# Three weight buffers instead of four for the fast projections, with their loads and half-sums placed elsewhere

**Profiler page.** One profiled execution on the slowest core, in us unless ns is written; L12 is line 12 of the kernel. 1 busy time (PEld: TensorE's weight loads), 2 busy tenths in 40 slices (PEclk: granted clock), 3 DMA queues, 4 the chain that ended last, 5 costly groups with the idle time before them and its releaser, 6 DMA issues.

```text
span 1345.7 us, 19124 instructions
## 1 busy us (share of the span) xinstructions
PE 1308.6 (97%) x7279; PEld 922.0 (69%) x7294; DVE 707.6 (53%) x1532; ACT 276.9 (21%) x582; POOL 59.0 (4%) x60
## 2 busy tenths in 40 slices
PE   8999999999999999999889999999999999999997
PEld 6888888888899888888785788854333433343332
DVE  4652389998426776733668686244323333332332
ACT  2311133220204000100344432034111211112112
POOL 0002112000000111100000000000000000000001
PEclk9999999999999999999999999999999999999999
DMA  7345333343447888787335138569999999999995
GB/s 270 126 152 161 105 126 125 127 144 125 162 151 266 318 306 301 229 259 242 126 126 188 64 117 351 221 237 408 415 428 427 427 428 428 427 428 427 426 422 218
DMA packets 122224, 350.99 MB, mean 261 GB/s; under 512 B 4768, under 2 KB 66464, under 8 KB 108704
## 3 DMA queue, kind: packets, MB, share of 16 engines
q1 hardware_dynamic: 120528, 348.68, 67.9%
q10 hardware_dynamic: 1616, 1.20, 0.3%
HBM read 348.82 MB, written 1.05 MB: 260 GB/s over the span
## 4 chain that ended last, share of the span: by engine, by line
PE 81%; DVE 8%; DMA 5%; ACT 3%; issue 2%; DVEq 1%; POOLq 0%; POOL 0%; ACTq 0%
PE bank L839 34%; PE bank L1329 22%; PE bank L1123 6%; PE bank L891 5%; DMA arena<-in_w_gate 5%; PE bank L1301 3%; PE bank L1419 3%; DVE arena L2022 2%; PE bank L1149 2%; DVE scratch L2036 1%; PE bank L1087 1%; ACT scratch L1690 1%; PE bank L1075 1%; PE bank L911 0%; DVE stat L2093 0%
## 5 line engine op out<-in xcount | busy, mean ns | idle before, releaser
L839 PE MATMUL bank<-hT,dense 128*128 128x256 f32 x1792 | 390.5, 380 | 0.8 <-ACT hT L1520 0.8
L839 PEld LDWEIGHTS bank<-hT,dense 128*128 128x128 f32 x1792 | 339.3, 190 | 50.5 <-issue 4.9
L1329 PE MATMUL bank<-arena,scratch 128*64 128x512 f32 x864 | 228.0, 597 | 5.8 <-DMA arena<-in_w_gate 3.3
L1329 PEld LDWEIGHTS bank<-arena,scratch 128*64 128x64 f32 x864 | 70.9, 137 | 130.4 <-issue 118.0
L839 PE MATMUL bank<-arena,dense 128*128 128x256 f32 x704 | 153.7, 380 | 0.4 <-DVE arena L2098 0.4
L839 PEld LDWEIGHTS bank<-arena,dense 128*128 128x128 f32 x704 | 133.3, 190 | 20.0 <-issue 2.0
L2022 DVE SCALAR_TENSOR_TENSOR arena<-arena,par 128x256 f32<-128x256 f32 x240 | 97.8, 489 | 0.0
L2593 DVE TENSOR_TENSOR scratch<-scratch,bank 128x512 f32<-128x512 f32 x64 | 41.2, 685 | 91.5 <-PE bank L1419 90.0
L1329 PE MATMUL bank<-arena,hT 128*64 128x512 f32 x336 | 78.0, 595 | 0.7 <-ACT hT L1808 0.7
L1123 PE MATMUL bank<-region,dense 128*128 128x256 f32 x352 | 76.1, 379 | 0.0
L2611 DVE SCALAR_TENSOR_TENSOR resid<-bank,lamp,resid 128x512 f32<-128x512 f32 x32 | 24.0, 750 | 94.3 <-PE bank L1329 94.3
(11 more groups left out here) (385 smaller groups left out, 1393.9 us busy)
## 6 DMA issues: line engine op xcount, KB each, us to landing
arena<-in_w_gate SPq DMA_DIRECT2D x21, 2048.0 KB, 22.7
arena<-in_w_up SPq DMA_DIRECT2D x20, 2048.0 KB, 21.6
dense<-in_w_in SPq DMA_DIRECT2D x17, 2048.0 KB, 8.1
arena<-in_w_down SPq DMA_DIRECT2D x17, 2048.0 KB, 25.0
arena<-in_w_ada SPq DMA_DIRECT2D x12, 2048.0 KB, 8.2
dense<-in_w_ffn_up SPq DMA_DIRECT2D x22, 1024.0 KB, 7.4
dense<-in_w_down SPq DMA_DIRECT2D x8, 2048.0 KB, 28.9
arena<-in_w_up SPq DMA_DIRECT2D x14, 1024.0 KB, 22.6
```

The costliest lines, as they stand in the source:

```text
L839: last = mm(dst, chunk(k, m), src[:, k, :], start=k == 0, stop=k == k_n - 1)
L1329: last = mm(dst[e * CAP:(e + 1) * CAP, :], tokens(k, e), w[e][:, k, :], start=k == 0, stop=k == k_n - 1)
```

**Old kernel.**

- median of 3 runs: 1347.54 us (1347.38 to 1348.15)
- the profiled execution: 1347.54 us, span 1345.7 us
- TensorE matmul busy: 1308.6 us, 97% of the span
- VectorE busy: 707.6 us, 53%
- ScalarE busy: 276.9 us, 21%
- 565 to 641 us (down projection): TensorE busy 76.00 of 76.00 us, DMA 244 GB/s
- 659 to 716 us (`qk`): TensorE 52.85 of 57.00 us, VectorE 38.25 us, DMA 92 GB/s
- 743 to 821 us (attention and `gate2`): TensorE 73.23 of 78.00 us, VectorE 58.85 us, DMA 121 GB/s
- 950 to 1050 us (experts): TensorE 99.31 of 100.00 us, DMA 426 GB/s

**Reference program.**

```python
# end of the first block
...
    u = causal_dwconv(h @ w_up, dw_w, dw_b)
    gate, val = jnp.split(u, 2, axis=-1)
    return (jax.nn.silu(gate) * val) @ w_down
# second block
    mod = c_act @ w_ada[l] + b_ada[l]
    h = rmsnorm(x, norm1_g[l]) * (1.0 + sc1[:, None, :]) + sh1[:, None, :]
    proj = h @ w_in[l]
    q_m, k_m, v_m, q_d, k_d, v_d, gate_m, gate_d = jnp.split(proj, IN_SPLITS, axis=-1)
...
    merged = jax.nn.sigmoid(gate_m) * y_m + jax.nn.sigmoid(gate_d) * y_d
    x = x + g1[:, None, :] * (merged @ w_out[l])
...
    y_ffn = hierarchical_moe(h2, w_group[l], b_group[l], w_expert[l], b_expert[l],
                             w_gate[l], w_up[l], w_down[l])
```

**Modification.** The ring of weight buffers for `qk`, `v` and `gate2` goes from four to three (slot 3 of `arena` leaves it). The first `qk` unit is asked for after the second unit of the down projection instead of the fourth, the second `qk` unit after the whole of it. Both expert-up matrices of the first pair are loaded early, both gate matrices after `gate2`. On VectorE the half-sums of `qk` 0 and 1 come ahead of the additions of the down projection, those of `qk` 2 to 7 one tile closer to their use, the `rope` and `unscale` steps move, and the half-sums of `gate2` 4 to 7 are placed in steps 3 to 6 and 9 to 12 of the attention, where they were in steps 2 to 9. One counter of the first layer norm gets a name of its own.

```diff
--- before.py
+++ after.py
@@ -115,7 +115,7 @@
 
 def buffer(n):
     if FAST0 <= n < FAST1:
-        return (2, 3, FAST0 % 2, 1 - FAST0 % 2)[(n - FAST0) % 4]
+        return (2, FAST0 % 2, 1 - FAST0 % 2)[(n - FAST0) % 3]
     return n % 2
 
 
@@ -160,7 +160,7 @@
 
 def sums_count(name, t):
 
-    return t + (1 if t < 4 else 2) if name == "qk" else NFAST + 2 + t
+    return t + (1 if t < 2 else 2) if name == "qk" else NFAST + 2 + t
 HALVES = ("glu", "up")
 SLOT = 4096
 
@@ -211,7 +211,7 @@
 
         gate_slot = [[expert[0], expert[1]], [dense[0][:], dense[1][:]]]
         up_slot, down_slot = [expert[2], expert[3]], [expert[4], expert[5]]
-        bufs = [dense[0][:], dense[1][:], expert[6], expert[3]]
+        bufs = [dense[0][:], dense[1][:], expert[6]]
 
         sum_sets = [[v3(arena[:, (3 * i + q) * 512:(3 * i + q + 1) * 512], P) for q in range(3)] for i in range(4)]
         token_sums = [v3(arena[:, 6144 + 512 * q:6144 + 512 * (q + 1)], P) for q in range(4)]
@@ -373,7 +373,7 @@
 
         params_in, consts_in, wdt_in, wroute_in = (sem(n) for n in ("params_in", "consts_in", "wdt_in", "wroute_in"))
         x_in = [sem(f"x_in{c}") for c in range(TT)]
-        dense_in = [sem(f"dense_in{s}") for s in range(4)]
+        dense_in = [sem(f"dense_in{s}") for s in range(3)]
         gate_in, up_in, down_in = ([sem(f"{n}_in{r}") for r in range(2)] for n in ("gate", "up", "down"))
         tile_done = sem("tile_done")
         tile_read = [sem(f"tile_read{b}") for b in range(NB)]
@@ -586,11 +586,8 @@
                 load("down", u, lambda t: v3(t[:, 0:KF * P], P), wdn[:, :, u * P:(u + 1) * P])
                 if u < 2:
                     load_ada(10 + u)
-                if u == 3:
+                if u == 1:
                     load("qk", 0, flat, wi2[:, :, 0:512])
-                if u == 5:
-                    sp.wait_ge(sem_("ada_summed"), 48)
-                    load("qk", 1, flat, wi2[:, :, 512:1024])
 
             def load_expert(slot, arrival, w, e, pair):
 
@@ -603,22 +600,23 @@
 
                 load_expert(slot_of(kind, e, pair), arrival[kind][pair % 2], inputs[kind], e, pair)
 
+            load("qk", 1, flat, wi2[:, :, 512:1024])
             load("qk", 2, flat, wi2[:, :, 1536:2048])
+            sp.wait_ge(sem_("ada_summed"), 48)
+            for e in range(2):
+                load_matrix("up", e, 0)
             load("qk", 3, flat, wi2[:, :, 2048:2560])
-            load_matrix("up", 0, 0)
             for u, c in enumerate((1024, 2560)):
                 load("v", u, flat, wi2[:, :, c:c + 512])
             for u in range(4):
                 load("gate2", u, flat, wi2[:, :, u * 512 + 3072:u * 512 + 3584])
             load("proj_m", 0, lambda t: v3(t, D), wpm)
-
-
-            sp.wait_ge(sem_("fast_part"), part_count("gate2", "first", 6))
-            load_matrix("gate", 0, 0)
             load("proj_d", 0, lambda t: v3(t, D), wpd)
+
+
             sp.wait_ge(tile_done, TILE["gate2", 7] + 1)
-            load_matrix("gate", 1, 0)
-            load_matrix("up", 1, 0)
+            for e in range(2):
+                load_matrix("gate", e, 0)
             load_matrix("down", 1, 0)
 
             sp.wait_ge(sem_("ossq_done"), 1)
@@ -1131,7 +1129,7 @@
                 if p in ("p1", "p3"):
                     pe.wait_ge(sem_("r1_out"), k + (1 if p == "p1" else 5))
                 elif k == 0:
-                    pe.wait_ge(sem_("sums_ready"), 5)
+                    pe.wait_ge(sem_("sums_ready"), 3)
 
             fast("qk", 0, "first", 0, 8, ready=first_tokens)
             fast("qk", 1, "first", 0, 8)
@@ -1504,11 +1502,11 @@
 
 
             def root(c):
-                act.wait_ge(sem_("x_var"), 2 * c + 1)
+                act.wait_ge(sem_("x_var"), c + 1)
                 f(rsum[:, c:c + 1], x_stat[:, 2 * c + 1:2 * c + 2], ACT.Sqrt).then_inc(sem_("x_std"), 1)
 
             root(0)
-            act.wait_ge(sem_("x_var"), 2)
+            act.wait_ge(sem_("x_mean"), 1)
             f(x_tok[:, 0, :], x_tok[:, 0, :], ACT.Identity, scale=rsum[:, 0:1], bias=rsum[:, 2:3]
               ).then_inc(sem_("xn_ready"), 1)
             root(1)
@@ -1532,7 +1530,7 @@
             f(dt_rows, bank[6][:, 0:T], ACT.Copy).then_inc(sem_("rows_copied"), 1)
             act.wait_ge(params_in, 16)
 
-            act.wait_ge(sem_("x_var"), TT + 2)
+            act.wait_ge(sem_("x_var"), TT + 1)
             own.do(f(dtx, dtr, ACT.Abs))
             own.do(f(dte, dtx, ACT.Exp, scale=-1.0))
             own.do(f(eal, par("a_log"), ACT.Exp))
@@ -1928,7 +1926,7 @@
 
             dve.wait_ge(sem_("x_std"), 1)
             do(V.reciprocal(rsum[:, 0:1], rsum[:, 0:1]))
-            stt(rsum[:, 2:3], x_stat[:, 0:1], -1.0, rsum[:, 0:1], ALU.mult, ALU.mult).then_inc(sem_("x_var"), 1)
+            stt(rsum[:, 2:3], x_stat[:, 0:1], -1.0, rsum[:, 0:1], ALU.mult, ALU.mult).then_inc(sem_("x_mean"), 1)
             x_half(1, 1)
             x_spread(1)
             dve.wait_ge(sem_("x_std"), 2)
@@ -2273,18 +2271,15 @@
                 tt(b[:, 2:4, :], f[:, 3:4, :].to_broadcast([P, 2, P]), b[:, 2:4, :], ALU.add
                    ).then_inc(sem_("fast_fixed"), 1)
 
+            weight_sums("qk", 0)
+            weight_sums("qk", 1)
             dve.wait_ge(sem_("resid_ready"), 2)
             for t in range(3):
                 b = wait_tile(dve, "down", t)
                 tt(resid[:, 2 * t:2 * t + 2, :], v3(b[:], T), resid[:, 2 * t:2 * t + 2, :],
                    ALU.add).then_inc(read_sem("down", t), 1)
                 wait_read(dve, TILE["down", t])
-                if t == 1:
-                    weight_sums("qk", 0)
-                    weight_sums("qk", 1)
             add_six("n2_part")
-            weight_sums("qk", 2)
-            weight_sums("qk", 3)
             dve.wait_ge(sem_("down_unit"), 4)
             b = bank[TILE["down", 3] % NB]
             tt(resid[:, 6, :], b[:, 0:T], resid[:, 6, :], ALU.add).then_inc(sem_("n2_part"), 1)
@@ -2385,33 +2380,33 @@
                 dve.wait_ge(sem_("rope_ready"), t + 1)
 
             for t in range(NFAST):
+                if t == 0:
+                    weight_sums("qk", 2)
                 fix_first("qk", t)
                 if t:
                     fix_second("qk", t - 1)
                     if t >= 2:
                         fix_third("qk", t - 2)
-                    if 2 <= t < 6:
+                    if t + 2 < NFAST:
                         weight_sums("qk", t + 2)
-                if t == 0:
+                if t == 1:
                     unscale()
-                if t >= 6:
-                    rope(2 * t - 12)
-                if t == 6:
-                    rope(1)
+                if t >= 4:
+                    rope(t - 4)
             fix_second("qk", NFAST - 1)
             fix_third("qk", NFAST - 2)
             fix_third("qk", NFAST - 1)
-            rope(3)
+            for t in (4, 5, 6):
+                rope(t)
             weight_sums("gate2", 0)
-            weight_sums("gate2", 1)
-            for t in range(4, 8):
-                rope(t)
-            weight_sums("gate2", 2)
-            weight_sums("gate2", 3)
+            rope(7)
+            for t in range(1, 4):
+                weight_sums("gate2", t)
             maxima(0)
             finish(0)
 
-            SUM_STEPS = {a + 2: (4 + a // 2, (0, 1) if a % 2 == 0 else (2, 3)) for a in range(8)}
+            SUM_STEPS = {3: (4, (0, 1)), 4: (4, (2, 3)), 5: (5, (0, 1)), 6: (5, (2, 3)), 9: (6, (0, 1)), 10: (6, (2, 3)),
+                         11: (7, (0, 1)), 12: (7, (2, 3))}
 
             dve.wait_ge(sem_("x_std"), TT + 2)
             do(tt(lam[:, 2:3], lam[:, 1:2], lam[:, 0:1], ALU.subtract))
```

**After the run.** The kernel now needs 0.63% more time.

The changed kernel takes 1355.46 us (median of 5 runs, 1355.13 to 1360.11) against 1347.54 us (5 runs, 1347.25 to 1348.15): 7.9 us more, ratio 1.0063 with a 95% interval of 1.0051 to 1.0076. The profiled execution of the changed kernel took 1353.81 us with a span of 1352.0 us, so its trace holds 6.3 us of the loss. It was the fastest of eleven recorded executions, and it had the highest mean granted clock (the clock that TensorE was given, as a share of 2.4 GHz): 0.996, where the ten others have 0.993 to 0.995 and took 1354.30 to 1360.11 us.

What follows compares the result with a forecast made beforehand. TensorE was taken to bound the kernel where the change acts: 1347.5 + 3.3 (down projection) + 1.7 (attention) = 1352.5 us, set to 1351.8 for possible bandwidth sharing, with a range of 1347.8 to 1354.4 us.

Steps and rivals of the forecast that it cites:

- both places: The down projection, 3.3 us slower, and the attention, net 1.7 us slower.
- the unit arrives 2.3 us early before, and 5.6 us of transfer come ahead of it, so a wait of 3.3 us: Down projection: the 2 MB qk load ahead of the third down unit makes TensorE wait 3.3 us near 584.1 us.
- the queue may share bandwidth in favour of the small unit, so 0.7 us less: Load queue, down projection: bandwidth may favour the small unit, so the likeliest time is 1351.8 instead of 1352.5 us.
- qk tiles: about 0: qk tiles: the cycle goes through ScalarE's copies and reads, VectorE's half-sums and rope stay in time; about 0.
- attention: 1.7 us, from sums of tile 7 that are ready 1.7 us late, the gain of the lighter steps being used up at tile 6: Attention: gate2 tile 7's sums are ready near 806.5 us, wanted at 804.8; steps 7 and 8's gain mostly goes; net 1.7 us.
- a wait costs its length: Down projection and attention: TensorE waits of 3.3 and 1.7 us were added at length, with no term for the clock.
- the forecast's two terms: A 3.3 us wait in the down projection and a net 1.7 us loss in the attention.
- Nothing came back later: From the down projection to the experts: a delay on TensorE reaches the end in full.

**Why the prediction was too low.**

The forecast was slower, 1351.8 us in a range up to 1354.4; the measured median is 1355.46 us, 7.9 us above the 1347.54 of before. Direction and both places were right. The step that failed is the price of a wait on TensorE: each was counted at its length alone, and the lower clock behind it was put at nothing.

**The main cause is the 2 MB `qk` load that now stands ahead of the third down unit in SyncE's queue.** Only that load moved, in the kernel before, gives 6.0 us more (interval 4.3 to 7.8 us). In the changed kernel's trace the third down unit lands 13.1 us after its issue instead of 7.6, TensorE waits 3.73 us for it, and the down projection ends 4.0 us late. The same load one down unit later costs nothing that can be measured (ratio 1.0005, 0.9995 to 1.0014), so it is the place in the queue and not the earlier traffic as such. The Trainium skill, "DMA: Bandwidth & Descriptors", section "Queues, rings and completion order", says that each DMA engine takes the descriptors of one ring in ring order; the later landing agrees.

**The second cause is the later half-sums in the attention:** moved alone, in the kernel before, they cost 2.45 us (interval 1.1 to 4.5 us). With the sums of tiles 6 and 7 one step earlier and the load put back, the changed kernel stands at a ratio of 1.0006 (0.9996 to 1.0015). The two costs add up to 8.45 us, which fits the 7.9 within their intervals.

- *Step "the unit arrives 2.3 us early before, and 5.6 us of transfer come ahead of it, so a wait of 3.3 us".* Mechanism right, term mis-sized: the unit lands 5.5 us later, nearly the 5.6 us forecast, but the margin was 1.9 us. The landing of this very unit took 7.6 us before, not the 7.1 us that is the median over the down units. The wait of 3.73 us, and 0.2 us in the six units behind it (57.22 us, against 56.98 for six eighths of the 75.97 us of before), make up the 4.0 us.
- *Step "the queue may share bandwidth in favour of the small unit, so 0.7 us less".* Wrong: nothing was shared in its favour.
- *Step "qk tiles: about 0".* Right: 4.0 us late before them and 4.0 us late after them, though VectorE had more to do in each tile.
- *Step "attention: 1.7 us, from sums of tile 7 that are ready 1.7 us late, the gain of the lighter steps being used up at tile 6".* The place and the cause were right, the pieces were not. Tile 6 waits 2.02 us, but three waits on ScalarE before it (0.42, 0.68 and 0.55 us) and some smaller gaps are gone, so TensorE starts tile 6 only 3.6 us late, where it came into the stage 4.0 us late. Tile 7 waits 1.07 us and not 1.7, as TensorE itself is late by then. With 0.2 us of small gaps, waiting makes up 0.9 us of the stage. The other 1.6 us of the measured 2.5 are clock: tile 6 takes 4.65 us from its start to the end of the 12 matmuls that took 2.93 instead of 1.60 us, and took 3.10 us before.
- *Step "a wait costs its length" (the sum has no term for the clock).* This is the step that failed. Behind the 2.02 us wait of the attention the clock read 0.70 and 0.73, a mixture of 1.2 and 2.4 GHz, and cost those 1.6 us. Behind the wait for the down unit it varies: 1.00 in the changed kernel's profiled execution, but 0.83 and then 0.96 in that of the early load alone, where the six down units behind the wait took 58.91 us instead of 57.22. With idle matmuls in place of the wait the clock stayed at 1.00 and the time was 4.35 us above before instead of 6.0. The Trainium skill, "TensorE: Matmul & The Clock Gate", section "HAM oscillation — how this bites in real kernels", describes a kernel whose TensorE waits for a DMA before every slice of its contraction and starts each slice at the lower clock. The trace of the early load alone agrees (0.83 behind a DMA wait of 3.9 us); the changed kernel's does not (1.00 behind one of 3.73 us).

In the trace of the changed kernel the waits come to 4.0 + 0.9 us, the lower clock to 1.6 us, and 0.2 us is given back at the end: 6.3 us. That the 4.9 us of waiting lie so near the 5.0 us of the forecast's two terms is luck, as the first was 0.7 us too small and the second 0.8 us too large. The other 1.6 us between the profiled execution (1353.81 us) and the median (1355.46 us) are not in a trace, but their clock is on record: 0.996 and 0.994. Two thousandths of 1354 us are about 2.7 us at full clock, by my estimate, and with the rounding anything from 1.4 to 4 us, so lower clock is enough to make up the difference. In which stage it fell in those runs is open.

Nothing came back later, as the prediction said: TensorE is 6.5 us late at the output projections and 6.3 us at the end. The shrinking of the ring from four buffers to three has no cost that these runs can tell: with both placements mended, 0.65 us by the medians, inside the noise.

**What to carry to other kernels.**

Before moving a load forward, look up the next load that the busiest engine needs, take the landing time of that very transfer from the trace, and compare its margin with the transfer time of what is put ahead of it in the queue; here 2 MB made it 5.5 us later and the margin was 1.9 us, while one place later in the queue cost nothing. Work that is moved "closer to its use" on an engine that is not the bottleneck becomes the bottleneck when it ends in the step in which it is wanted. A wait on TensorE costs its length and, now and then, half-speed matmuls behind it, 1.5 to 1.7 us each time in these traces, so an estimate needs a term for it and a wider range upwards.

**What was not expected of the hardware.**

A wait of only 2.02 us on TensorE was followed by a lower clock in all three traces that have it (0.70 in the changed kernel's window from 800 to 803 us), while one of 3.73 us left the clock at 1.00 in one execution and a nearly equal one of 3.9 us brought it to 0.83 in another. Behind a wait of 1.9 us in the norm, between the down projection and the `qk` tiles, 16 matmuls took 5.42 us instead of 3.73 in two of the eight traces that have it: that of the kernel before with the early load alone, and that of the changed kernel with the load put back. So the length of a wait did not tell whether the clock falls. The timed runs spread accordingly: 1351.42 to 1357.48 us with the early load alone, against 1347.98 to 1350.88 us for the kernel with both placements mended on the same chip.
